# Squared-ReLU feed-forward: ScalarE takes the positive part, VectorE multiplies it with PSUM, and the row factor moves to the residual

### What is the reference?

```python
h2 = _rmsnorm(x, norm2_g[i])          # x * rsqrt(mean(x*x) + eps) * gain, row by row
x = x + jnp.square(jax.nn.relu(h2 @ w_up[i])) @ w_down[i]
```

### What does the change do?

ScalarE reads the up product from PSUM and writes its positive part to a buffer `act_c`. VectorE multiplies that with the product in PSUM, which gives the square of the positive part in one operation. The row factor is squared once (two numbers per partition) and applied in the residual sum, which becomes `product * factor + h`. The diagonal, the broadcast product and its copy are gone from both feed-forwards. In ScalarE's list the high part of the activation was placed behind `hi(i, 1)` of the strip two after up j; now the positive part has that place, and the high part comes behind `hi(i + 1, 0)`, the first half of the next strip.

```diff
+            def up_relu(base, a0, j):
+                act.wait_ge(strip_done, up_strip(base, j) + 1)
+                nc.scalar.activation(act_c, bank(up_bank(j), 2), ACT.Relu).then_inc(up_taken, 1)
+
+            def up_high(base, a0, j, abuf, before):
+                act.wait_ge(up_evac, a0 + j + 1)
+                act.wait_ge(strip_done, down_strip(base, j - 2) + 1 if j >= 2 else before)
+                c = slice(1024 * (j % 2), 1024 * (j % 2) + 1024)
+                nc.scalar.activation(XH[abuf][:, c], act_q, ACT.Copy).then_inc(a_hi, 1)
+
             def mlp(base, a0, abuf, before):
+                j = 0
                 for i in range(2, 16):
-                    hi(base + i)
-                    for j in range(8):
-                        if up_strip(0, j) == i - 2:
-                            act.wait_ge(sq_ready, a0 + j + 1)
-                            act.wait_ge(strip_done, down_strip(base, j - 2) + 1 if j >= 2 else before)
-                            c = slice(1024 * (j % 2), 1024 * (j % 2) + 1024)
-                            nc.scalar.activation(XH[abuf][:, c], act_q, ACT.Copy).then_inc(a_hi, 1)
+                    hi(base + i, 0)
+                    if j and i - 3 == up_strip(0, j - 1):
+                        up_high(base, a0, j - 1, abuf, before)
+                    hi(base + i, 1)
+                    if j < 8 and i - 2 == up_strip(0, j):
+                        up_relu(base, a0, j)
+                        j += 1
+                up_high(base, a0, 7, abuf, before)
...
-            def residual(s, gain):
+            def residual(s, gain, scale=None):
...
-                    x = V.tensor_tensor(h[:, t, c], h[:, t, c], bank(b), ALU.add)
+                    if scale is None:
+                        x = V.tensor_tensor(h[:, t, c], h[:, t, c], bank(b), ALU.add)
+                    else:
+                        x = V.scalar_tensor_tensor(h[:, t, c], bank(b), rstd_n[:, 2 * scale + t:2 * scale + t + 1],
+                                                   h[:, t, c], ALU.mult, ALU.add)
...
+            def square_rstd(i):
+                r = rstd_n[:, 2 * i:2 * i + 2]
+                link(V.tensor_tensor(r, r, r, ALU.mult))
...
             row_scale(3)
-            broadcast_rstd(3, bank(0))
+            square_rstd(3)
...
-                dve.wait_ge(strip_done, at(done, 4))
-                V.scalar_tensor_tensor(act_q.rearrange("p (c u) -> p c u", u=S),
-                                       bank(4 + 2 * (j % 2), 2).rearrange("p (c u) -> p c u", u=S), 0.0,
-                                       bc(rB.unsqueeze(1), [P, 4, S]), ALU.max, ALU.mult).then_inc(up_evac, 1)
                 n = a0 + j + 1
-                dve.wait_ge(up_evac, at(n, 2))
-                V.tensor_tensor(act_q, act_q, act_q, ALU.mult).then_inc(sq_ready, 1)
-                dve.wait_ge(sq_ready, at(n, 2))
+                dve.wait_ge(up_taken, at(n, 2))
+                V.tensor_tensor(act_q, bank(up_bank(j), 2), act_c, ALU.mult).then_inc(up_evac, 1)
                 dve.wait_ge(a_hi, at(n, 2))
                 c = slice(1024 * (j % 2), 1024 * (j % 2) + 1024)
                 V.tensor_tensor(XL[abuf][:, c], act_q, XH[abuf][:, c].bitcast(f32), ALU.subtract).then_inc(a_lo, 1)
...
             def mlp_products(s0, s1):
                 filled_strip(s0)
-                strip(s0 + 1, 0, 12)
-                broadcast_rstd(bank(0))
-                strip(s0 + 1, 12)
-                pe.wait_ge(rb_taken, bcasts[0])
+                strip(s0 + 1)
                 strip(s0 + 2)
```

More of the change, by code:

```diff
@@ L155, in build @@
         act_q = AR[:, 14664:15688]
+        act_c = AR[:, 0:1024]
         comb2 = gbuf[1][:, 0:256]
@@ L260, in build @@
         up_evac = sem("up_evac")
-        sq_ready = sem("sq_ready")
+        up_taken = sem("up_taken")
         a_hi, a_lo = sem("a_hi"), sem("a_lo")
@@ L424, in build, with up_bank @@
         MLP_TURNS = FF // 512 // 2 - 1
+        def up_bank(j):
+            return 4 + 2 * (j % 2)
         def up_strip(base, j):
@@ L1466, in _, with activate @@
             row_scale(3)
-            broadcast_rstd(3, bank(0))
-            def activate(j, done, a0, abuf, i=None):
+            square_rstd(3)
+            def activate(j, a0, abuf, i=None):
                 def at(count, per_turn):
                     return count if i is None else i * per_turn + count
-                dve.wait_ge(strip_done, at(done, 4))
-                V.scalar_tensor_tensor(act_q.rearrange("p (c u) -> p c u", u=S),
-                                       bank(4 + 2 * (j % 2), 2).rearrange("p (c u) -> p c u", u=S), 0.0,
-                                       bc(rB.unsqueeze(1), [P, 4, S]), ALU.max, ALU.mult).then_inc(up_evac, 1)
                 n = a0 + j + 1
-                dve.wait_ge(up_evac, at(n, 2))
-                V.tensor_tensor(act_q, act_q, act_q, ALU.mult).then_inc(sq_ready, 1)
-                dve.wait_ge(sq_ready, at(n, 2))
+                dve.wait_ge(up_taken, at(n, 2))
+                V.tensor_tensor(act_q, bank(up_bank(j), 2), act_c, ALU.mult).then_inc(up_evac, 1)
                 dve.wait_ge(a_hi, at(n, 2))
@@ L1500, in mlp @@
                 for j in (0, 1):
-                    activate(j, up_strip(base, j) + 1, a0, abuf)
+                    activate(j, a0, abuf)
                 if base == MLP1:
@@ L1508, in mlp @@
                     for j in (2, 3):
-                        activate(j, up_strip(base, j) + 1, a0, abuf, i)
+                        activate(j, a0, abuf, i)
             mlp(MLP1, 0, 0)
-            residual(IN2 - 1, g45)
+            residual(IN2 - 1, g45, 3)
             for b in range(4):
@@ L1845, in _ @@
             row_scale(6)
-            broadcast_rstd(6, bank(0))
+            square_rstd(6)
             mlp(MLP2, 8, 1)
-            residual(NS - 1, None)
+            residual(NS - 1, None, 6)
         @block.tensor
@@ L1919, in strip @@
                         pe.wait_ge(a_lo, at(a_n[0], 2))
-                b0 = 4 + 2 * (d["j"] % 2) if m == "up" else d.get("pair", 0)
+                b0 = up_bank(d["j"]) if m == "up" else d.get("pair", 0)
                 for n_step, (o, k) in enumerate(steps[first:last]):
```

### What does the profiler show before the change?

How to read it: one execution, slowest core, us unless ns; L and a number is a source line. 1 busy time by engine, 2 the same in 40 slices (tenths; PEclk the granted TensorE clock), 3 DMA queues, 4 the chain that set the end, 5 groups by cost and what they waited for, 6 DMA issues and landing times.

```text
span 874.3 us, 13275 instructions
## 1 busy us (share of the span) xinstructions
PE 865.4 (99%) x5362; PEld 753.0 (86%) x5362; DVE 458.7 (52%) x666; ACT 429.2 (49%) x590; POOL 679.1 (78%) x389
## 2 busy tenths in 40 slices
PE   9999999999999999999999999999999999999998
PEld 7898887898899999998887797777788899999996
DVE  5697652423444221335788899559955552323233
ACT  6674486366354443343763645636455454434430
POOL 3789473958679999988898879812638889999881
PEclk9999999999999999999999999999999999999999
DMA  9865352534545666654854554520224446566531
GB/s 336 337 218 195 121 192 96 192 122 145 169 168 184 203 199 215 210 191 147 295 169 133 174 177 140 187 84 1 97 98 143 161 153 216 195 196 216 198 110 49
DMA packets 65555, 149.22 MB, mean 171 GB/s; under 512 B 4801, under 2 KB 10977, under 8 KB 65377
## 3 DMA queue, kind: packets, MB, share of 16 engines
q1 hardware_dynamic: 65504, 148.53, 50.8%
HBM read 147.47 MB, written 1.05 MB: 170 GB/s over the span
## 4 chain that ended last, share of the span: by engine, by line
PE 87%; DVE 6%; POOL 2%; ACT 2%; DMA 2%; issue 1%; SPq 0%; ACTq 0%; DVEq 0%
PE ps L1878 75%; PE ps L2059 2%; POOL w_lo L680 2%; PE ps L2033 2%; PE ps L1971 1%; PE ps L2045 1%; DMA h<-in_x 1%; PE ps L2305 1%; DVE xn L1768 1%; DVE arena L1321 1%; PE ps L2223 1%; PE ps L2244 1%; DMA raw<-in_w_in 1%; PE ps L2167 1%; PE ps L2012 0%
## 5 line engine op out<-in xcount | busy, mean ns | idle before, releaser
L680 POOL TENSOR_TENSOR w_lo<-raw,w_hi 128x512 fp32r<-128x512 f32 (+2 forms) x364 | 667.2, 1870 | 140.9 <-ACT w_hi L723 140.8
L723 ACT ACTIVATE w_hi<-raw 128x1024 fp32r<-128x1024 f32 (+3 forms) x193 | 247.8, 1321 | 255.4 <-PE ps L1878 119.4
L1878 PE MATMUL ps<-w_hi,x_hi 128*128 128x512 f32 (+1 forms) x672 | 266.8, 397 | 1.3 <-POOL w_lo L680 1.1
L1878 PE MATMUL ps<-w_hi,x_lo 128*128 128x512 f32 (+1 forms) x672 | 259.9, 387 | 0.0
L1878 PE MATMUL ps<-w_lo,x_hi 128*128 128x512 f32 (+1 forms) x672 | 259.8, 387 | 0.0
L1878 PE MATMUL ps<-x_hi,w_hi 128*128 128x256 f32 x704 | 201.7, 287 | 0.0
L1878 PE MATMUL ps<-x_hi,w_lo 128*128 128x256 f32 x704 | 199.3, 283 | 0.0
L1878 PE MATMUL ps<-x_lo,w_hi 128*128 128x256 f32 x704 | 199.2, 283 | 0.0
L1878 PEld LDWEIGHTS ps<-w_hi,x_hi 128*128 128x128 f32 x672 | 126.3, 188 | 33.4 <-issue 6.5
L1878 PEld LDWEIGHTS ps<-w_hi,x_lo 128*128 128x128 f32 x672 | 126.2, 188 | 25.8
L1878 PEld LDWEIGHTS ps<-w_lo,x_hi 128*128 128x128 f32 x672 | 126.4, 188 | 22.3
(11 more groups left out here) (285 smaller groups left out, 818.0 us busy)
## 6 DMA issues: line engine op xcount, KB each, us to landing
raw<-in_w_up SPq DMA_DIRECT2D x32, 1024.0 KB, 5.4
raw<-in_w_down SPq DMA_DIRECT2D x32, 1024.0 KB, 4.8
raw<-in_w_in SPq DMA_DIRECT2D x31, 1024.0 KB, 5.3
raw<-in_w_xkv SPq DMA_DIRECT2D x8, 1024.0 KB, 5.1
raw<-in_w_out SPq DMA_DIRECT2D x8, 1024.0 KB, 4.9
raw<-in_w_xq SPq DMA_DIRECT2D x4, 1024.0 KB, 5.1
raw<-in_w_xo SPq DMA_DIRECT2D x4, 1024.0 KB, 4.9
raw<-in_w_in SPq DMA_DIRECT2D x6, 512.0 KB, 7.9
```

The source lines that it names most:

```text
L680: x = nc.gpsimd.tensor_tensor(LO[s % 2][:, 2048 * q + d0:2048 * q + d1], RAW[n % 3][:, d0:d1], HI[s % 2][:, 2048 * q + d0:2048 * q + d1].b ...
L723: nc.scalar.activation(HI[s % 2][:, 2048 * q + c0:2048 * q + c1], RAW[n % 3][:, c0:c1], ACT.Copy).then_inc(hi_done, 1)
L1878: last = T.matmul(dst, l, r, start=start and i == 0, stop=stop and i == 2, skip_group_check=w_stationary)
```

### What were the times without the change?

| what | value |
|---|---|
| time, median of 3 | 876.5 us (876.34 to 876.64) |
| span of the profiled execution | 874.3 us |
| TensorE matmul busy | 865.4 us (99%) |
| GpSimd busy | 679.1 us (78%) |
| VectorE busy | 458.7 us (52%) |
| ScalarE busy | 429.2 us (49%) |
| share of TensorE in the chain of work that ended last | 87% |
| VectorE low part of the activation, L1484, 128x1024, 16 times | 3112 ns mean |
| VectorE square, L1480, 128x1024, 16 times | 1883 ns mean |
| VectorE positive part and row factor, L1475, 128x1024, 16 times | 1225 ns mean |
| VectorE residual sum, L1177, 128x512, 20 times | 688 ns mean |
| ScalarE copy out of PSUM, L738, 128x512, 24 times | 594 ns mean |

### What was predicted before the run?

TensorE was taken to bound the kernel in both feed-forwards. Two waits of about 4 us less 0.9 us for the broadcast products made 7 us more, so 883.5 us, range 879 to 887.5 us.

### Did it help?

Change in run time: +0.99%.

The changed kernel took 885.78 us (median of 4 runs, 884.53 to 885.91), the kernel before 876.57 us (876.34 to 877.02): a ratio of 1.0099 with a 95% interval of 1.0085 to 1.0113. It is slower by 9.2 us. The spans of the profiled executions differ by 884.1 - 874.3 = 9.8 us. The intervals of the experiments further down are wider, because one run of the kernel before (884.27 us at a mean granted clock of 0.996, among 876.43 to 876.95 us at 1.000) and one of an experiment (896.56 us among 887.70 to 888.31) stand far from the rest, and no trace shows why.

A forecast was written before the change was run, and what follows sets the result against it.

The forecast's parts named there:

- The mechanism: In both feed-forwards, the high part for j = 0 waits behind a late-loaded weight half, so TensorE waits for down 0.
- That VectorE's work is off the path: Both feed-forwards: TensorE bounds, so removed VectorE work is worth nothing by itself; only the broadcast products save, about 0.9 us together.
- That only the first strip has no room: Most strips have two TensorE strips between up j and down j and fit; j = 0 has only up 1.
- the last up strip: j = 7 in each feed-forward: no weight half comes between, so about 1 us stays to spare.
- The size of the waits: TensorE waits before down 0: 3.3 to 4.3 us in the first feed-forward, 3.4 to 4.4 us in the second.
- The term that was mis-sized: the clock: TensorE after the waits: a lower clock would add to the time; no size was given.
- That the residual with a factor costs what the sum cost: Residual sum: its new form should cost the same as the plain sum, so no time was added.
- The way to the other side: Weight half lands some 4 us earlier as VectorE disturbs GpSimd less; no wait, 875.6 us; within 0.2%, 10%.

### Why was the prediction right?

The prediction was 883.5 us (879 to 887.5), slower; 885.78 us was measured, 9.2 us over the kernel before where 7 us were forecast. The mechanism was right. That the middle of the forecast came within 2.3 us is in part luck: it left out 4.2 us of slow matmuls and put the waits 1.5 us too long.

The main cause of the outcome is one place in ScalarE's program order. The first product of a feed-forward is cut into eight up strips and the second into eight down strips. For the first up strip, the high part of the activation was put behind the rounding of half a weight strip whose load lands late. So TensorE, which needs both parts of the activation (the rounded high part, and the low part that VectorE takes as the remainder) for the first down strip, waits 3.27 us in one feed-forward and 3.26 us in the other, and its clock is at half for a while after each wait. With that one operation put ahead of the weight half and everything else of the change kept, the kernel took 874.56 us instead of 885.78. With that one operation put behind it in the otherwise untouched kernel before, it took 888.24 us instead of 876.88.

- **That VectorE's work is off the path.** Right but for 0.7 us. VectorE lost 56.7 us of work, and the changed kernel without the two waits stands only 2.3 us under the kernel before. Of this, two products that are gone from TensorE explain 0.9 us, and 0.7 us is a wait of TensorE for VectorE at 502 us, between the feed-forwards, which the forecast did not count and the changed kernel no longer has.
- **That only the first strip has no room.** Right. The forecast saw that one strip of TensorE work lies between up 0 and down 0, where most others have two, and that the weight half stands in between in ScalarE's list. TensorE waited for the low part exactly twice, once in each feed-forward. For the last up strip, which also has one strip of room, 1 us to spare was forecast; the low part ended at 866.83 us, and the first bank of down 7 was done at 872.75, 2.72 us after its start (the distance from bank to bank), so 3.2 us were to spare. This term was too small, without effect on the time.
- **The size of the waits.** 3.3 to 4.3 us and 3.4 to 4.4 us were forecast by adding rows: the start of the weight half (257.20 us, measured 257.61), its 2.01 us, the high part's 1.06 us, the low part. Measured were 3.27 and 3.26 us, just under both ranges. The low part was put at 2.14 to 3.11 us and took 1.81 and 1.78: it started later within an operation of GpSimd, and its end followed the end of that operation (see the last section).
- **The term that was mis-sized: the clock.** The prediction said that a lower TensorE clock after the waits would add to the time, and left it at nothing in its sum. It cost 4.2 us: 14 matmuls of 512 columns at a granted clock of 0.50 (1.2 GHz) behind the first wait, 7 behind the second. With 26 small matmuls filling each wait the clock stayed at 1.00 and the kernel took 881.60 us, 4.2 us less, though the low part came nearly as late as before. The waits were forecast near 4 us each and were about 0.7 us shorter, which hid part of the gap. The Trainium skill, page "TensorE: Matmul & The Clock Gate", section "Wait — 56ns, not 53.3ns?", puts matmuls of 512 columns at the lower level 426.7 ns from start to start; the trace agrees, with 0.43 us (263.12 to 263.55 us).
- **That the residual with a factor costs what the sum cost.** Nearly: 751 ns against 687 ns in the median. Only the last of the eight stands at the end of the kernel, so this is 0.06 us there.
- **The way to the other side.** For no wait to arise, the load would have had to land some 4 us earlier. It did not: it starts when GpSimd frees the buffer, and VectorE had done little in that stretch before, so that there was little to take away. The wait before the weight half ended with the load at 257.61 us, 0.4 us later than before, of which 0.3 us is the later start of the feed-forward.

### What carries over to other kernels?

An engine that works through one list in order pays for a late load with everything that stands behind it (here ScalarE: 4.75 us with the input of the next work ready). Before an operation is moved in such a list, look at when the operations now ahead of it start, and what releases them. Look at the first and last turn of a pipeline by themselves, since they can have half the room of the others; here 14 of 16 turns had room enough and the first of each feed-forward cost all of the loss. And when a change lets TensorE sit idle for some microseconds, add to the wait the matmuls behind it at the lower clock: here about 2 us on top of each 3.3 us.

### What did the runs show of the hardware that was not expected?

**Equal waits, unequal clock.** Two gaps of 3.27 and 3.26 us in the same program, with the same work before and behind them, were followed by 14 slow matmuls in one case and 7 in the other (2.8 and 1.4 us lost). With the high part late in the otherwise untouched kernel before, the gaps were longer, 3.78 and 3.77 us, and 7 slow matmuls followed each. So the length of the gap does not tell the price in these four cases, and what does is open.

**VectorE's low part ends a fixed time behind GpSimd.** The same 128x1024 subtraction took 4.36 us in the kernel before and 2.49 us in the changed one, at the same place (the last strip of the second feed-forward). The timelines of VectorE and GpSimd there, first before:

```profile
853.02 4.36 DVE L1484 TENSOR_TENSOR x_lo<-arena,x_hi 128x1024 fp32r<-128x1024 f32 x1 [1.20 <-ACT x_hi L930]
```

```profile
851.34 4.96 POOL L680 TENSOR_TENSOR w_lo<-raw,w_hi 128x2048 fp32r<-128x2048 f32 x1 [1.86 <-ACT w_hi L723]
```

and after:

```profile
864.34 2.49 DVE L1506 TENSOR_TENSOR x_lo<-arena,x_hi 128x1024 fp32r<-128x1024 f32 x1 [1.13 <-ACT x_hi L936]
```

```profile
861.12 4.63 POOL L685 TENSOR_TENSOR w_lo<-raw,w_hi 128x2048 fp32r<-128x2048 f32 x1 [1.86 <-ACT w_hi L728]
```

GpSimd's subtraction ends at 856.30 and 865.75 us, VectorE's at 857.38 and 866.83 us: 1.08 us later both times, though VectorE started 1.68 us into GpSimd's operation in one case and 3.22 us in the other. The traces show the same for all 16 low parts of the kernel before and all 16 of the changed one: each ends 1.08 or 1.09 us behind the GpSimd subtraction in which it started, while its own duration lies anywhere from 1.38 to 4.38 us. So most of a long duration looks like waiting for GpSimd, and a later start makes it shorter.

This also sets the end of TensorE's first wait in the changed kernel. GpSimd's operation there, with the low part starting at 260.60 us:

```profile
256.74 4.59 POOL L685 TENSOR_TENSOR w_lo<-raw,w_hi 128x2048 fp32r<-128x2048 f32 x1
```

It ends at 261.33 us and the low part at 262.41 us, again 1.08 us later. A forecast of such an operation's end would better start from the end of the GpSimd operation beside it than from a mean duration. That VectorE and GpSimd lock each other out was argued from these traces and not tested by a run that moves GpSimd's operation alone. The Trainium skill, page "Trainium Architecture — The Big Picture", section "What this means for kernel authors", says that the two share a port pair in SBUF under an exclusive lock; these traces agree with it.
